# Compression of cached keys as three products per pair of blocks, with cache pages staged in DRAM

**Profile.** The page is one execution under the profiler, slowest core; times in us unless marked ns, Lnnn a source line. Parts: engine busy times, 40 slices in busy tenths (PEclk is TensorE's granted clock), DMA queues, the critical chain, the costliest instruction groups (busy, mean ns, idle before and its releaser), DMA issues. The chain is left out here.

```text
span 2443.0 us, 34263 instructions
## 1 busy us (share of the span) xinstructions
PE 2236.0 (92%) x11788; PEld 1615.3 (66%) x11788; DVE 1213.2 (50%) x2761; ACT 547.1 (22%) x1292; POOL 153.7 (6%) x277
## 2 busy tenths in 40 slices
PE   5999988888898999999989999888889889999997
PEld 4744776755544788888866457776554548888886
DVE  2544453366346654545444535525562575455444
ACT  2221322164113111100012204223541241110001
POOL 0010011322000000000000101113210000000000
PEclk9999898998898999999999999998988999999998
DMA  5213123535322022222122222335452211122121
GB/s 224 72 47 117 38 87 96 172 129 172 143 112 78 35 82 91 84 86 87 55 107 72 69 97 59 94 105 175 139 183 116 86 70 69 69 104 84 69 104 63
DMA packets 79676, 240.76 MB, mean 99 GB/s; under 512 B 13721, under 2 KB 56026, under 8 KB 68514
## 3 DMA queue, kind: packets, MB, share of 16 engines
q1 hardware_dynamic: 55170, 179.19, 20.9%
q0 software_dynamic: 12544, 41.96, 5.4%
q10 hardware_dynamic: 11808, 17.56, 2.1%
HBM read 226.59 MB, written 20.40 MB: 101 GB/s over the span
## 5 line engine op out<-in xcount | busy, mean ns | idle before, releaser
L347 PE MATMUL ps<-ring,hT 128*128 128x512 f32 (+5 forms) x1152 | 371.1, 550 | 12.1 <-issue 6.3
L347 PEld LDWEIGHTS ps<-ring,hT 128*128 128x128 f32 (+1 forms) x1152 | 176.5, 175 | 193.3 <-issue 177.9
L772 PE MATMUL ps<-ring 128*128 128x256 f32 x1024 | 270.9, 407 | 0.0
L2286 PE MATMUL ps<-hT,ring 128*128 128x272 f32 x1024 | 242.8, 395 | 1.8 <-DVEq L237 1.8
L2286 PEld LDWEIGHTS ps<-hT,ring 128*128 128x128 f32 x1024 | 195.7, 191 | 42.8 <-issue 1.2
L772 PEld LDWEIGHTS ps<-ring 128*128 128x128 f32 x1024 | 196.0, 202 | 29.8 <-issue 4.5
L263 POOL DMA_DIRECT2D ring<-in_cx x128 | 69.2, 540 | 1426.9 <-issue 1282.5
L2432 PE MATMUL ps<-ring,arena 128*128 128x256 f32 x640 | 148.3, 380 | 2.2 <-DVEq L237 2.2
L2432 PEld LDWEIGHTS ps<-ring,arena 128*128 128x128 f32 x640 | 121.3, 190 | 21.0 <-issue 4.6
L2286 PE MATMUL ps<-arena,ring 128*128 128x272 f32 x512 | 122.7, 393 | 3.5 <-DVE arena L2347 3.5
L347 PE MATMUL ps<-hT,ring 128*128 128x272 f32 x512 | 117.7, 392 | 0.0
(11 more groups left out here) (430 smaller groups left out, 3223.7 us busy)
## 6 DMA issues: line engine op xcount, KB each, us to landing
ring<-in_wst SPq DMA_DIRECT2D x52, 2048.0 KB, 8.0
ring<-in_cx POOLq DMA_DIRECT2D x128, 128.0 KB, 2.3
ring<-in_cx SPq DMA_DIRECT2D x128, 128.0 KB, 2.0
ring<-in_kx SPq DMA_DIRECT2D x128, 64.0 KB, 1.9
ring<-in_kx POOLq DMA_DIRECT2D x128, 64.0 KB, 2.2
ring<-in_mkv SPq DMA_DIRECT2D x4, 2048.0 KB, 7.7
out_win_s<-in_win SPq DMA_DIRECT2D x16, 508.0 KB, 7.7
ring<-in_ahead SPq DMA_DIRECT2D x3, 2048.0 KB, 7.5
```

The costliest lines, as they stand in the source:

```text
L347: ins = nc.tensor.matmul(bank[rows, 0:n], a, b, start=(m < groups), stop=(m >= len(mms) - groups))
L772: ins = nc.tensor.matmul(self.sums(k)[:, :, at:at + NC_S + 1], w, tok[:, j % 8, k], start=False, stop=(j == J - 1))
L2286: ins = nc.tensor.matmul(bank(s, m), w[:, k, :], b[:, k, :], start=(k == 0), stop=(k == 3))
```

**Old kernel.**

| | before |
|---|---|
| time, median of 3 runs | 2459.3 us (2447.93 to 2461.77) |
| span of the profiled execution | 2443.0 us |
| TensorE (PE) busy | 2236.0 us, 92% |
| VectorE (DVE) busy | 1213.2 us, 50% |
| ScalarE (ACT) busy | 547.1 us, 22% |
| HBM read, written | 226.59 MB, 20.40 MB |
| PE share of the chain that ended last | 32% |
| granted TensorE clock from 450 to 460 us, as a share of full speed (PE busy there) | 0.52 (6.19 us) |

**Computes.**

```python
def compress(x, pos_emb, w1, w2):          # x: (B, T, G, 64); CMP_LEN 32, CMP_STRIDE 16, CMP_HIDDEN 128
    B, T, G, D = x.shape
    nc = (T - CMP_LEN) // CMP_STRIDE + 1
    r = CMP_LEN // CMP_STRIDE
    sub = x[:, :(nc + r - 1) * CMP_STRIDE].reshape(B, nc + r - 1, CMP_STRIDE, G, D)
    blocks = jnp.concatenate([sub[:, j:j + nc] for j in range(r)], axis=2)
    blocks = blocks + pos_emb[:, None, :]
    flat = blocks.transpose(0, 1, 3, 2, 4).reshape(B, nc, G, CMP_LEN * D)
    return jax.nn.silu(flat @ w1) @ w2

def nsa_sample(...):
    kc = compress(full[:, :, 0], cmp_pos[0], cmp_w1[0], cmp_w2[0])
    vc = compress(full[:, :, 1], cmp_pos[1], cmp_w1[1], cmp_w2[1])
    ...
    o = nsa_attend(q, pos, gates, kc, vc, c_end, kb, vb, wfull[:, :, 0], wfull[:, :, 1], w_pos)
```

**Patch.** The compression takes two samples at once and splits blocks of 16 tokens into even and odd ones. One product multiplies the even blocks by the second half of the weights, one the odd blocks by the first half, and one the sums of neighbours by the sum of the two halves; the third less the other two gives the blocks that begin on an even one, and the first plus the second, shifted, those that begin on an odd one. There are 8 units per layer (4 pairs of samples, keys and values) of 3 x 8 products. VectorE makes the sums of blocks and of weights and combines the results. The prompt's blocks ride as extra columns of the last two units, the position embeddings as extra columns of the first two. The pages go from the cache to a DRAM tensor by the GpSimd queue, and from there to SBUF 2 MB at a time. The sample states of the mLSTM are loaded in quarters. The stage `prompt_compress` is merged into `prompt_attention`, and the finish of the mLSTM has no products.

```diff
-        ("cmp0", 0), ("cmpw", 3), ("cmp1", 1), ("cst", 2), ("cmp2", 0), ("cmp3", 1), ("cmp4", 0), ("cmp5", 1), ("cmp6", 0), ("cmp7", 1),
-        ("k0", 2), ("k1", 0), ("win0", 1), ("v0", 3), ("v1", 1), ("k2", 2), ("k3", 0), ("win1", 3), ("v2", 1), ("v3", 2),
+        ("u0", 1), ("cmpw", 3), ("u1", 0), ("cst", 2), ("u2", 1), ("u3", 0), ("u4", 1), ("u5", 0), ("u6", 1), ("u7", 0),
+        ("win0", 1), ("k0", 2), ("k1", 0), ("v0", 3), ("v1", 1), ("k2", 2), ("k3", 0), ("win1", 3), ("v2", 1), ("v3", 2),
...
+SLOT_AT = {1: 0, 0: 4224, 2: 8320, 3: 12416}
+RING_W = 16512
+POS_AT = 4096
+LAST_AT = 4608
+CST_AT = (8320, 9344)
+WSUM_AT = 10368
+PAIRS = DB // 2
...
-GATHERED = [f"cmp{b}" for b in range(1, DB, 2)] + ["k1", "v0", "v1", "k3", "v2", "v3"]
+GATHERED = ["k1", "v0", "v1", "k3", "v2", "v3"]
...
+        def stage_pages(pool, l):
+
+            def landed(pair):
+                pool.wait_ge(gathered, l * IN_LAYER + (pair + 1) * PAIR_STAGED)
+                pool.sem_inc(pairs_staged, 1)
+            for pair in range(PAIRS):
+                with pool.Fori(0, 2 * NPG // 4) as i:
+                    for j in range(4):
+                        page = pool.value_load(pages[0:1, bass.ds(i * 4 + (2 * NPG * pair + j), 1)], min_val=0,
+                                               max_val=POOL - 1)
+                        src = din["cx"][bass.ds(page + l * POOL, 1)].rearrange("a k p w -> (a k) p w")
+                        pool.dma_start(staged[:, pair, :, bass.ds(i * (4 * P) + P * j, P)], src).then_inc(gathered, 16)
+                if pair:
+                    landed(pair - 1)
+            landed(PAIRS - 1)
...
+                elif n[0] == "u":
+                    pair, k = int(n[1:]) // 2, int(n[1:]) % 2
+                    if n == "u0":
+                        sp.dma_start(ring[:, POS_AT:POS_AT + P],
+                                     din["cpos"][bass.ds(l, 1)].rearrange("a p w -> (a p) w")).then_inc(pos_ld, 16)
+                    if n == "u7":
+                        sp.wait_ge(cst_st[0], 32)
+                    sp.wait_ge(pairs_staged, pair + 1)
+                    sp.dma_start(dst, staged[k, pair]).then_inc(loaded[s], 16)
...
+            def span(self, u):
+
+                at, main, n = {0: (0, 0, 33), 1: (POS_AT, 8, 33), 6: (0, 0, 36), 7: (LAST_AT, 0, 36)}.get(
+                    u, (SLOT_AT[1 - u % 2], 0, 32))
+                return at, main, n
+
+            def pages(self, u, j, odd, main=False):
+                at, skip, n = self.span(u)
+                if main and u < 2:
+                    at, n = at + 16 * skip, 32
+                return ring[:, at:at + P * n].rearrange("p (s j r c) -> p j r s c", j=8, r=2, c=8)[:, j, odd], 8 * n
...
+                            pe.wait_ge(pos_ld, 16)
+                        arrived(pe, f"u{u}")
+                        if u:
+                            pe.wait_ge(self.even_out, u)
+                        if u >= 2:
+                            pe.wait_ge(self.ev2, u - 1)
+                    if part == 2 and u:
+                        pe.wait_ge(self.odd_ok, u)
+                    if part == 4:
+                        if u:
+                            self.outputs(pe, u - 1)
+                            pe.wait_ge(self.even_ok, u)
+                        if u < 2:
+                            pe.wait_ge(self.weights_ok, u + 1)
+                    if kind == 2:
+                        pe.wait_ge(self.sums_ok, 2 * u + part - 3)
+                    for j in range(4 * (part % 2), 4 * (part % 2) + 4):
+                        w = (self.w1[:, k, 1, j, :], self.w1[:, k, 0, j, :], self.wsum[:, k, j, :])[kind]
+                        data, n = self.pages(u, j, kind == 1, main=(kind == 2))
+                        o = skip if kind == 2 else 0
+                        ins = nc.tensor.matmul(ps[:, 5 + kind, o:o + n], w, data, start=(j == 0), stop=(j == 7))
+                    if part % 2:
+                        ins.then_inc(self.prod, 1)
...
+            def take_even(self, act, u):
+                n = 8 * self.span(u)[2]
+                act.wait_ge(self.prod, 3 * u + 1)
+                if u:
+                    act.wait_ge(self.hid_ok, 2 * u)
+                nc.scalar.copy(self.even[:, 0:n], ps[:, 5, 0:n]).then_inc(self.even_out, 1)
...
+            def add_pairs(self, dve, u):
+
+                at, skip, n = self.span(u)
+                if u < 2:
+                    at, n = at + 16 * skip, 32
+                v = ring[:, at:at + P * n].rearrange("p (s j r c) -> p r s j c", j=8, r=2, c=8)
+                dve.wait_ge(self.prod, 3 * u + 1)
+                for half in range(2):
+                    e, o = [v[:, r, :, 4 * half:4 * half + 4, :] for r in range(2)]
+                    nc.vector.tensor_tensor(e, e, o, ALU.add).then_inc(self.sums_ok, 1)
+
+            def take_odd(self, dve, link, u):
+
+                n = 8 * self.span(u)[2]
+                dve.wait_ge(self.prod, 3 * u + 2)
+                dve.wait_ge(self.even_out, u + 1)
+                if u:
+                    dve.wait_ge(self.hid_ok, 2 * u)
+                link(nc.vector.tensor_tensor(self.odd[:, 0:n - 2], ps[:, 6, 0:n - 2], self.even[:, 2:n], ALU.add))
+                ins = nc.vector.tensor_tensor(self.even[:, 0:n], ps[:, 6, 0:n], self.even[:, 0:n], ALU.add)
+                ins.then_inc(self.odd_ok, 1)
+                if u < 2:
+                    dve.wait_ge(self.odd_ok, u + 1)
+                    at = (256, 1)[u]
+                    link(nc.vector.tensor_copy(stat[:, 158 + u:159 + u], self.even[:, at:at + 1]))
+
+            def finish_even(self, dve, u):
+
+                a = self.span(u)[1]
+                b = 8 * self.span(u)[2] if u >= DB - 2 else a + 256
+                dve.wait_ge(self.prod, 3 * u + 3)
+                dve.wait_ge(self.odd_ok, u + 1)
+                nc.vector.tensor_tensor(self.even[:, a:b], ps[:, 7, a:b], self.even[:, a:b],
+                                        ALU.subtract).then_inc(self.even_ok, 1)
...
+            PAIRS_AT = {(0, 2): 1, (1, 3): 2, (3, 0): 3}
...
-                comp.products(pe, 4)
...
-        def prompt_compress(l, comp):
-            block = new_stage()
-
-            @block.tensor
-            def _(pe):
-                comp.products(pe, 12)
-                comp.prompt_outputs(pe)
-
-            @block.scalar
-            def _(act):
-                comp.hidden(act)
-                for k in range(2):
-                    comp.hidden(act)
-                    comp.prompt_hidden(act, k)
-
-            @block.vector
-            def _(dve):
-                link = dve_chain(dve)
-                comp.evict(dve)
-                comp.prompt_evict(dve, link)
...
+                comp.products(pe, 8)
+                comp.prompt_keys(pe)
+                comp.products(pe)
+                pe.wait_ge(comp.xev2, 1)
+                scores(0)
+                scores(1)
+                comp.products(pe)
+                turn(0)
+                scores(2)
+                comp.products(pe, 2)
+                turn(1)
+                scores(3)
+                comp.prompt_values(pe)
+                pe.wait_ge(comp.xev2, 2)
+                values(0)
+                turn(2)
+                values(1)
                 comp.outputs(pe, DB - 1)
+                turn(3)
+                values(2)
+                values(3)
...
+                comp.add_pairs(dve, DB - 2)
+                comp.take_odd(dve, link, DB - 2)
+                comp.evict(dve, DB - 3)
+                comp.finish_even(dve, DB - 2)
+                comp.take_prompt_keys(dve)
                 shift(0)
-                for t in range(TP):
-                    gated_rows(t)
-                    if t + 1 < TP:
-                        shift(t + 1)
-                    if t:
-                        output(t - 1)
-                    if t == 2:
-                        comp.evict(dve)
-                    dve.wait_ge(pt, t + 1)
-                    link(nc.vector.tensor_copy(eT[:, 0:4, :], ps[0:n, 1, :].rearrange("p (h t) -> p h t", h=4)))
-                    nc.vector.tensor_copy(eT[:, 4:8, :], ps[0:n, 2, :].rearrange("p (h t) -> p h t", h=4)).then_inc(ptc, 1)
-                output(TP - 1)
-                comp.evict(dve)
+                comp.add_pairs(dve, DB - 1)
+                shift(1)
+                gated_rows(0)
+                comp.take_odd(dve, link, DB - 1)
+                comp.evict(dve, DB - 2)
+                gated_rows(1)
+                shift(2)
+                comp.finish_even(dve, DB - 1)
+                gated_rows(2)
+                shift(3)
+                comp.take_prompt_values(dve)
+                gated_rows(3)
+                comp.evict(dve, DB - 1)
...
-    a["cx"] = c8.transpose(4, 0, 3, 7, 2, 5, 6, 1).reshape(L * POOL, P, 256)
+    c8 = c[:, :, :, :, 0:2].reshape(POOL, 4, 2, 8, 2, L, 2, G, HD)
+    a["cx"] = c8.transpose(5, 0, 6, 4, 8, 3, 2, 1, 7).reshape(L * POOL, 2, P, P)
```

(212 more changed lines are left out.)

130 lines of the change are left out of this document (59 added, 71 removed).

**Effect.** New time over old: 1.0415, so slower.

The kernel became slower: 2554.84 us (median of 4 runs, 2551.37 to 2559.67) beside 2453.85 us (2447.93 to 2461.77), a ratio of 1.0415 with a 95% interval of 1.0384 to 1.0446. About 101 us were added where 55 were to go.

The account below looks back on a forecast made before the run. TensorE, busy for 92% of the span, was taken as the bound. Product savings of 112 us less 17 (VectorE's shadow), 15 (additions), 15 (clock) and 10 (staging) gave 55 us gained: 2404 us, range 2368 to 2445.

Parts of the forecast that it names:

- The way to a slower time: GpSimd queue: 128 pages a layer, 1.4 us apart, compete with weights; 38 us waits per layer, about 2480 us; slower 0.10.
- the staging term: Staging of cache pages: every page moves twice while the first weights load, costing 10 us.
- 112 of products: Compression on TensorE, both layers: three products for four save 60 us, prompt and positions as extra columns 52 us.
- 17 for products in VectorE's shadow: Finish of the mLSTM heads: VectorE ends the stage, so removing its products shortens nothing; 17 us lost over two layers.
- 15 for its additions: VectorE in compression: additions and small sums add 65 us, of which 15 us exposed as third products wait.
- 15 for the clock: TensorE: more idle time lowers its granted clock, costing 15 us by estimate.
- The products were to cost 211 us: Compression's main products on TensorE: 768 of 1024 records with some 3.6% more columns, about 211 us from 270.9.

**Why the prediction was wrong: the staging was priced as traffic, not as a date.**

The kernel took 2554.84 us where 2404 (2368 to 2445) were predicted, 4.2% slower and not faster.

**The main cause.** In the changed kernel TensorE stands still for 140.3 us, some 35 us twice in each layer, for cache pages that are staged through DRAM. Two things of the change make them late together. The copies are cut into 256 rows of 512 B, and so one queue needs 2.86 us for a page, and the last of the first layer's 128 goes out 397 us into the execution. And a pair of samples is reported as staged, which lets its loads go, only when the next pair's 32 copies have been issued, in the first layer 89 to 94 us after its own last one. So the second pair had landed at 227 us and was loaded at 304, where the ring had room for it at 255 (when its first load goes out in the kernel with 1 KB rows); the third had landed at 318 and was loaded at 398, where the ring had room at 302. Each was taken away alone: with rows of 1 KB and the report unchanged the kernel took 2400.26 us, and with the report after 8 pages of the next pair and the rows unchanged 2414.25 (a single run), with 11.8 us of waits left. Either is enough; without any copies it is 2399.33. Of the 154.6 us between the changed kernel and the one with 1 KB rows, 140.3 are the wait itself. The rest fits the clock: TensorE was busy 17.3 us longer for the same 11,172 instructions (2174.0 against 2156.7 us), and its granted clock had a mean of 0.56 over a wait and 0.67 right after it.

**The step that failed** is the term "Staging moves every page twice while the first weights load; 10 us". As traffic it was nearly right: copies in rows of 512 B that run and are waited for by nobody cost 14.6 us (2413.97 against 2399.33), and copies in rows of 1 KB that are waited for 0.9 (2400.26 against 2399.33). What had no term was when the last copy of a pair is known to have landed. The way to a slower time did name it, with 1.4 us a page, the last pair after 179 us, waits of 38 us per layer and 2480 us in all. It was the right way, with half the wait that was measured (70 us per layer), and slower was given a chance of 0.10. Its pace came from a row for copies of 128 rows of 1 KB into SBUF; the diff has 256 rows of 512 B. The same row says 0.54 us for an issue of 128, and the trace after 1.06 for 256. The trace after has, on top, a pause at every seventh page that no row before could show. That the report lags a pair stood in the diff, and no term and no rival had it.

**What held.** Without the staging term the sum was 65 us (112 of products less 17 for products in VectorE's shadow, 15 for its additions and 15 for the clock), and the kernel without copies is 56.6 us faster than the one before (2455.91 in the same set of runs); with the term it was 55, and the kernel with 1 KB rows is 55.7 us faster. That it comes so close is in part luck. In the profiled executions TensorE is busy 79.3 us less with 1 KB rows than before (2156.7 against 2236.0), where 112 less 15 for the clock were forecast, and empty for 29.5 us more (236.5 against 207.0), where 42 were: two errors that cancel. The rows of the products did shrink, by 123 us (270.9 to 199.1, and 51.6 gone), but busy times of groups overlap, so they can't be summed as the engine's: before, the groups by tile and shape add up to 2,386 us of an engine busy for 2,236. Where the gain lies is seen from the first starts of each stage in the traces, both layers added:

| us, two layers | before | changed | with 1 KB rows |
|---|---|---|---|
| mLSTM for prompt and samples, and its finish | 345.5 | 468.8 | 318.3 |
| turning keys, compression's last units, prompt attention over them | 157.1 | 127.8 | 126.2 |
| from there to the MLP | 633.7 | 643.4 | 639.3 |

The merged stage gives 29 us even in the changed kernel, and the mLSTM part 27 as soon as nothing waits; the stretch behind them loses 6 to 10. The waits for pages all lie in the mLSTM part, and turn its 27 us of gain into 123 of loss.

**Sizes.** The products were to cost 211 us and cost 206.8, with 1 KB rows 199.1. VectorE's additions of 1,024 columns were taken at 1.2 us and measured 1.22. The finish of the mLSTM heads was to lose 17 us over two layers, since VectorE ends it. The timeline of the kernel before, then that of the kernel with 1 KB rows:

```profile
396.26 0.59 PE L764 MATMUL ps<-ring 128*128 128x2 f32 x2 [3.12 <-ACTq L237]
...
408.40 0.66 PE L1302 MATMUL ps<-cst,arena 128*128 128x128 f32 x4 [0.60 <-ACTq L237]
```


```profile
385.66 5.34 DVE L1410 SCALAR_TENSOR_TENSOR arena<-arena,stat 128x128 f32<-128x128 f32 x20
...
391.17 1.09 PE L1446 MATMUL ps<-cst,arena 128*128 128x128 f32 x4 [13.86 <-DVEq L250]
```

VectorE's last group still takes 5.34 us, and TensorE stands empty before the next stage for 13.86 us, 27.7 over two layers. In the kernel before it was empty there for 3.7 us a layer (3.12 and 0.60), so 20 us of it are new, where 17 were counted. From the last product ahead of it to the first of the next stage, the stage takes 15.85 us in either layer, against 17.26 and 15.76 before: taking its products out shortened next to nothing, as forecast. Not isolated are the 15 us each for VectorE's additions and for the clock; only their sum with the rest is borne out.

**What stays open.** Why the queue pauses after every seventh copy of 256 rows, and not with 128, was not tried by itself. What ends a pause the trace shows. The copy issued at 287.83 us is a seventh one:

```profile
L291 POOL DMA_DIRECT2D staged_pages<-in_cx x1: 1062/1062/1062, 287.8 to 287.8; - x1
...
DMA to landing us min/median/max: 7.0/7.0/7.0
```

It lands at 294.87, and the next goes out at 295.26. All 36 pauses of the changed kernel end so, 0.4 us after the seventh copy has landed: at no time are more than seven under way, and a pause is the time that the last of them takes to land. With 1 KB rows at most six were under way, and no two issues were more than 3.8 us apart. VectorE, idle from 282 to 313 us, does not hold the queue. Why seven is the most, and what makes the landing slower, 6.4 us against 2.4, no run here shows; the software queue moved 76,032 packets against 18,688 with 1 KB rows and 6,400 without the copies, 272 a copy against 48. The Trainium skill, in DMA: Bandwidth & Descriptors, section SWDGE vs HWDGE vs iDMA, says that for a DMA issued from GpSimd a program on one of its cores computes the descriptors. The trace agrees as far as the issue goes, 1.06 us for 256 rows and 0.52 for 128.

**What to carry to other kernels.**

A buffer between two queues is priced by the moment at which its consumer may read it: the pace of the copies by their own shape (how many rows they are cut into, not bytes alone), plus the place in the program where they are reported. When a diff moves a transfer to another queue or cuts it into smaller rows, look for a row of that queue with that shape before taking its time over, and compare the date of the last report with the date at which the bottleneck asks. A wait that ends on a load says nothing yet about whether the copies or their report were late: the issue that stands just ahead of the load tells, and the landing of the last copy that the load needs.

**What was not expected of the hardware.**

- Copies of 128 KB from DRAM to DRAM by the GpSimd queue: as 256 rows of 512 B 1.06 us to issue, 6.4 us to landing, 2.86 us a page with the pauses; as 128 rows of 1 KB 0.52, 2.4 and 1.52 us. At the slower pace the DMA engines were 0.43 busy while TensorE waited, and after every seven copies the queue stood still until the seventh had landed.
- The granted clock of TensorE had a mean of 0.56 in a wait of 35 us without products, after 1.00 before it, and of 0.67 over the next 10 us with products again.
